# Two token runs 1024 apart on each core, narrow sliding tiles, values weighed in f32, and low parts on VectorE

### What is the reference?

```python
def fox_mixer(q, k, v, log_f):          # 8 heads of 64
    F = jnp.cumsum(log_f, axis=1)
    s = q @ k.T * 64 ** -0.5 + (F[:, None] - F[None, :])
    s = where(key position <= query position, s, -inf)
    return softmax(s) @ v

def layer(x):                           # x: 2048 tokens x 1024
    h = rmsnorm(x, pre_attn_g)
    qa, ka, va, qb, kb, vb, f = split(h @ w_in)
    # 8 query heads, 2 key heads; a query sees its chunk of 64 tokens and the
    # chunk before it, with a bias by distance and one sink a head
    out_a = swa_sink_mixer(qa, ka, va, sinks, rel_table)
    out_b = fox_mixer(qb, kb, vb, log_sigmoid(f + forget_b))
    x = x + rmsnorm(concat(out_a, out_b) @ w_out, post_attn_g)
    h = rmsnorm(x, pre_ffn_g)
    u = h @ w_up                        # 2 x 2816 columns
    c = conv_b + sum over i in 0..2 of (u shifted by 2 - i tokens) * conv_w[i]
    a, g = split(c)
    y = (gelu_tanh(a) * g) @ w_down
    return x + rmsnorm(y, post_ffn_g)
```

### What does the change do?

A core's 256 tokens become two runs of 128, 1024 tokens apart, each with its own halo of two (260 columns in all, 130 a run). The sequence is laid out so that the first run ends at key tile 7 and the second at key tile 15; the key tiles 8 to 15 are thus seen by the second run alone, and the forgetting scores, their rough maxima, the exponentials and the weighing are 130 columns wide there. The sliding heads make, for each run, a tile of its own 128 keys by 128 queries and one of the 128 keys before by 66 queries. The values are no longer split: weights and values stay plain f32, and one plain f32 matmul weighs a tile where three rounded ones did. The own projections take 512 tokens of x for 384. The rough forgetting scores use 128 rows, half of them zero, for 64. In the MLP VectorE makes all low parts and GpSimd none, ScalarE makes the first tap, `w_down` follows three steps behind instead of two, and a fourth bank takes up-projections. The key parts of the `kv` stage are split by ScalarE (high) and VectorE (low) instead of VectorE and GpSimd. The core of the diff:

```diff
...
+SPLIT = True
 OWN = S // CORES
 HALO = 2
-Q = OWN + HALO
-Q0 = S - Q
-WIN = 384
-W0 = S - WIN
-WT = WIN // P
-QW = Q0 - W0
+PARTS_OF_OWN = 2
+QC = P + HALO
+Q = PARTS_OF_OWN * QC
 NT = S // P
 BLK = 256
 NB = S // BLK
+WIN = PARTS_OF_OWN * BLK
+WT = WIN // P
+HALF = NT // 2
+ENDS = (HALF - 1, NT - 1)
+OWN_BLOCKS = (NB // 2 - 1, NB - 1)
+NEAR = P // 2 + HALO
+BAND = P + NEAR
...
+def halves(tile, n=QC):
+
+    return tile.rearrange("p (c n) -> p c n", c=PARTS_OF_OWN, n=n)
+
+
+def queries(tile):
+
+    return halves(tile, BLK)[:, :, BLK - QC:]
+
+
+def owned(tile):
+
+    return halves(tile)[:, :, HALO:]
...
-                        i = three_passes(nc, ps[:, u % 3, 0:n], wh[:, k], wl[:, k], x_hi[:, k, WIN - n:], x_lo[:, k, WIN - n:],
-                                         k == 0, k == KD - 1)
+                        if u < 2:
+                            i = three_passes(nc, ps[:, u % 3], wh[:, k], wl[:, k], x_hi[:, k], x_lo[:, k], k == 0, k == KD - 1)
+                        else:
+                            i = three_passes(nc, halves(ps[:, u % 3, 0:Q]), wh[:, k], wl[:, k], queries(x_hi[:, k]), queries(x_lo[:, k]),
+                                             k == 0, k == KD - 1)
...
+NEAR_ENDS = tuple(t for last in ENDS for t in (last - 1, last))
+
+
+def causal_part(nc, c, out, t):
+
+    if t in ENDS:
+        return nc.tensor.matmul(out[:, 0:QC], c["eye"][:], c["causal"][:, 0:QC], start=False, stop=True)
+    return nc.tensor.matmul(out[:, 0:HALO], c["eye"][:], c["causal"][:, QC:QC + HALO], start=False, stop=True)
...
-    FIRST_QUARTER, HEAD_QUARTERS = 13, 30
-    AT = {"R": (0, 1, 2), "T": (7,), "C": (11,), "S": (16, 17, 18), "O": (23, 24, 25), "D": (27, 29, 30)}
+    FIRST_QUARTER, HEAD_QUARTERS = 13, 28
+    AT = {"R": (0,), "T": (4,), "C": (8,), "S": (12,), "O": (18,), "D": (22, 23, 25)}
...
+        BANDS = PARTS_OF_OWN * BAND
+        band = lambda tile: tile.rearrange("p (c n) -> p c n", c=PARTS_OF_OWN)
+        near_keys = lambda c: slice(c * BLK, c * BLK + P)
+        own_keys = lambda c: slice(c * BLK + P, (c + 1) * BLK)
+        own_queries = lambda c: slice(c * QC + HALO, (c + 1) * QC)
+        near_queries = lambda c: slice(c * QC, c * QC + NEAR)
+
+
+        seen_by = lambda t: slice(0 if t < HALF else QC, Q)
...
                 def score(h, t):
-                    keys = slice(t * P, (t + 1) * P)
-                    out = bank(TURN["S", h, t])[:, 0:Q]
+                    out = bank(TURN["S", h, t])
 
                     pe.wait_ge(side_read, TURN["C", h, 0] + 1)
-                    nc.tensor.matmul(out, win["k_hh"][:, head_kv(h), keys], q_hl[:, h % 2], start=True, stop=False)
-                    nc.tensor.matmul(out, win["k_l1"][:, head_kv(h), keys], q_h1[:, h % 2], start=False, stop=True).then_inc(side, 1)
+                    for e in range(PARTS_OF_OWN):
+                        for keys, cols, at, n in ((own_keys(e), own_queries(e), 0, P), (near_keys(e), near_queries(e), P, NEAR)):
+                            scores = out[:, e * BAND + at:e * BAND + at + n]
+                            nc.tensor.matmul(scores, win["k_hh"][:, head_kv(h), keys], q_hl[:, h % 2, cols], start=True, stop=False)
+                            i = nc.tensor.matmul(scores, win["k_l1"][:, head_kv(h), keys], q_h1[:, h % 2, cols], start=False, stop=True)
+                    i.then_inc(side, 1)
 
                 def output(h, t):
-                    out = ps_o[:, 0:Q]
-                    if t == 0:
-                        if h:
-                            pe.wait_ge(o_done, h)
-                        pe.wait_ge(sink_split, h + 1)
-                        nc.tensor.matmul(out, sink_w[:], sink_hi[:], start=True, stop=False)
-                        nc.tensor.matmul(out, sink_w[:], sink_lo[:], start=False, stop=False)
-                    pe.wait_ge(p_lo_done, h * WT + t + 1)
-                    nc.tensor.matmul(out, win["v_hi"][:, t, head_kv(h)], p_hi[:, t], start=False, stop=False)
-                    nc.tensor.matmul(out[0:HD], win["v_lo"][:, t, head_kv(h)], p_hi[:, t], start=False, stop=False)
-                    i = nc.tensor.matmul(out, win["v_hi"][:, t, head_kv(h)], p_lo[:, t], start=False, stop=t == WT - 1)
-                    if t == WT - 1:
-                        i.then_inc(weighted, 1)
+                    if h:
+                        pe.wait_ge(o_done, h)
+                    pe.wait_ge(sink_exp, h + 1)
+                    nc.tensor.matmul(ps_o[:, 0:Q], sink_w[:], sink_e[:], start=True, stop=False)
+                    pe.wait_ge(exp_done, h + 1)
+                    for e in range(PARTS_OF_OWN):
+                        nc.tensor.matmul(ps_o[:, own_queries(e)], win["v"][:, 2 * e + 1, head_kv(h)], prob[:, e, 0:P], start=False, stop=False)
+                        i = nc.tensor.matmul(ps_o[:, near_queries(e)], win["v"][:, 2 * e, head_kv(h)], prob[:, e, P:BAND], start=False,
+                                             stop=e + 1 == PARTS_OF_OWN)
+                    i.then_inc(weighted, 1)
...
                 def fox_rough(h, t):
                     b = t // TB
-                    pe.wait_ge(fox_q_in, 16)
+                    pe.wait_ge(fox_q_in, 32)
                     pe.wait_ge(k_hi_done, b * 2 + h // 4 + 1)
-                    out = bank(TURN["X", h, t])[:, 0:Q]
-                    masked = t >= NT - WT
-                    i = nc.tensor.matmul(out, k_hi[half_of(h), b % 2, h // 2, t % TB * P:(t % TB + 1) * P], fox_q[half_of(h), h // 2],
-                                         start=True, stop=not masked)
-                    if masked:
-                        i = nc.tensor.matmul(out, c["eye"][:], c["causal"][:, t - NT + WT], start=False, stop=True)
+                    cols = seen_by(t)
+                    out = bank(TURN["X", h, t])
+                    i = nc.tensor.matmul(out[:, 0:Q - cols.start], k_hi[:, b % 2, h // 2, t % TB * P:(t % TB + 1) * P], fox_q[:, h, cols],
+                                         start=True, stop=t not in NEAR_ENDS)
+                    if t in NEAR_ENDS:
+                        i = causal_part(nc, c, out, t)
                     i.then_inc(side, 1)
...
-    RING = 11
-    LAG = 7
+    RING = 8
+    LAG = 4
...
                 def score(u):
                     h, t = HEAD_TILES[u]
                     keys = slice(t * P, (t + 1) * P)
+                    cols = seen_by(t)
                     if t == 0:
                         pe.wait_ge(row_done, h + 1)
                         if h:
                             pe.wait_ge(placed, 16 * 6)
                         else:
                             pe.wait_ge(first_in, 16 * 6)
-                    if t == (0 if h else NT // 2):
+                    if t == (0 if h else HALF):
                         pe.wait_ge(k_in[h % 2], h // 2 * 48 + 48)
                     if u >= BANKS:
                         pe.wait_ge(exp_done, u - BANKS + 1)
-                    out = ps_s[:, u % BANKS, 0:Q]
-                    masked = t >= NT - WT
-                    nc.tensor.matmul(out, k_hh[:, h % 2, keys], q_hl[:, h], start=True, stop=False)
-                    i = nc.tensor.matmul(out, k_l1[0:HD + 1, h % 2, keys], q_h1[:, h], start=False, stop=not masked)
-                    if masked:
-                        i = nc.tensor.matmul(out, c["eye"][:], c["causal"][:, t - NT + WT], start=False, stop=True)
+                    out = ps_s[:, u % BANKS]
+                    scores = out[:, 0:Q - cols.start]
+                    nc.tensor.matmul(scores, k_hh[:, h % 2, keys], q_hl[:, h, cols], start=True, stop=False)
+                    i = nc.tensor.matmul(scores, k_l1[0:HD + 1, h % 2, keys], q_h1[:, h, cols], start=False, stop=t not in NEAR_ENDS)
+                    if t in NEAR_ENDS:
+                        i = causal_part(nc, c, out, t)
                     i.then_inc(scored, 1)
 
                 def weigh(u):
                     h, t = HEAD_TILES[u]
-                    out = ps_o[:, h % 2, 0:Q]
-                    if t % (NT // 2) == 0:
-                        pe.wait_ge(v_lo_done, 2 * h + t // (NT // 2) + 1)
+                    cols = seen_by(t)
+                    if t % HALF == 0:
+                        pe.wait_ge(v_in[h // 2 % 2][t // HALF], h // 4 * 16 + 16)
                     if t == 0:
+                        pe.wait_ge(made, 5)
                         if h >= 2:
                             pe.wait_ge(o_done, h - 1)
-                    pe.wait_ge(hi_done, u + 1)
-                    nc.tensor.matmul(out, v_hi[:, h % 2, t], p_hi[:, u % RING], start=t == 0, stop=False)
-                    nc.tensor.matmul(out[0:HD], v_lo[:, h % 2, t], p_hi[:, u % RING], start=False, stop=False)
-                    d, p = lo_before(u + 1)
-                    if by_dve(u):
-                        pe.wait_ge(lo_dve, d)
-                    else:
-                        pe.wait_ge(lo_pool, p)
```

(121 more changed lines are left out.)

499 lines of the change are left out of this document (204 added, 295 removed).

### What does the profiler show before the change?

How to read it: one execution, slowest core, us unless ns; L and a number is a source line. 1 busy time by engine, 2 the same in 40 slices (tenths; PEclk the granted TensorE clock), 3 DMA queues, 4 the chain that set the end, 5 groups by cost and what they waited for, 6 DMA issues and landing times. The chain is left out here.

```text
span 858.8 us, 16490 instructions; the slowest of 8 cores (836.9 to 858.8 us)
## 1 busy us (share of the span) xinstructions
PE 708.0 (82%) x4761; PEld 639.5 (74%) x4761; DVE 568.8 (66%) x1030; ACT 293.9 (34%) x531; POOL 323.7 (38%) x299
## 2 busy tenths in 40 slices
PE   4664799999899999999955988968598888988872
PEld 4664698878787878888745877758588888988872
DVE  4865346555666575764644999964677777777775
ACT  5523222212222222212033665646523333333322
POOL 1220122212131222222144777765525555555531
PEclk9866687877899989999857999979799999999996
DMA  8674522221313223111189887146224444444401
GB/s 248 198 185 113 142 87 66 87 66 38 115 51 103 59 94 115 39 47 42 50 181 227 207 189 178 30 147 200 76 87 155 153 148 148 148 148 150 161 10 49
DMA packets 49694, 101.60 MB, mean 118 GB/s; under 512 B 4840, under 2 KB 31848, under 8 KB 47240
## 3 DMA queue, kind: packets, MB, share of 16 engines
q1 hardware_dynamic: 47192, 97.65, 39.6%
q10 hardware_dynamic: 2416, 2.90, 1.2%
HBM read 84.06 MB, written 16.47 MB: 117 GB/s over the span
## 5 line engine op out<-in xcount | busy, mean ns | idle before, releaser
L1492 POOL TENSOR_TENSOR all_parts<-all_raw,all_parts 128x1024 fp32r<-128x1024 f32 x48 | 133.2, 2793 | 115.5 <-ACT all_parts L1560 115.5
L139 PE MATMUL mlp_units<-mlp_h_hi,all_parts 128*128 128x258 f32 x344 | 100.9, 293 | 39.3 <-DVE mlp_u L1683 27.0
L1027 PE MATMUL kv_v<-all_parts,kv_x_hi 128*128 128x260 f32 x512 | 97.0, 315 | 12.0 <-DVE kv_x_lo L826 11.6
L139 PEld LDWEIGHTS mlp_units<-mlp_h_hi,all_parts 128*128 128x128 f32 x344 | 66.2, 192 | 43.7 <-issue 43.4
L140 PE MATMUL mlp_units<-mlp_h_lo,all_parts 128*128 128x258 f32 x344 | 98.6, 287 | 0.0
L141 PE MATMUL mlp_units<-mlp_h_hi,all_parts 128*128 128x258 f32 x344 | 98.3, 286 | 0.0
L1247 POOL TENSOR_TENSOR fox_p_lo<-fox_prob,fox_p_hi 128x258 fp32r<-128x258 f32 x96 | 80.2, 855 | 44.7 <-DVE fox_p_hi L1324 27.7
L963 DVE SCALAR_TENSOR_TENSOR attention_fox_top<-kv_steps,kv_negF,attention_fox_top 128x258 f32<-128x258 f32 x120 | 57.4, 482 | 58.9 <-PE kv_steps L1119 50.8
L1027 PEld LDWEIGHTS kv_v<-all_parts,kv_x_hi 128*128 128x128 f32 x512 | 76.8, 208 | 20.5 <-issue 13.5
L139 PE MATMUL kv_k<-kv_x_hi,all_parts 128*128 128x256 f32 x256 | 85.3, 333 | 0.0
L1492 DVE TENSOR_TENSOR all_parts<-all_raw,all_parts 128x1024 fp32r<-128x1024 f32 x25 | 57.5, 2300 | 30.7 <-ACT all_parts L1560 30.6
(11 more groups left out here) (235 smaller groups left out, 1846.6 us busy)
## 6 DMA issues: line engine op xcount, KB each, us to landing
all_raw<-w_a SPq DMA_DIRECT2D x22, 512.0 KB, 4.2
all_raw<-w_g SPq DMA_DIRECT2D x22, 512.0 KB, 3.6
all_raw<-w_down SPq DMA_DIRECT2D x22, 512.0 KB, 4.4
all_parts<-k_parts SPq DMA_DIRECT2D x21, 512.0 KB, 8.0
all_raw<-xT SPq DMA_DIRECT2D x8, 1024.0 KB, 6.0
all_raw<-w_own SPq DMA_DIRECT2D x10, 512.0 KB, 9.9
v_all<-all_raw SPq DMA_DIRECT2D x16, 260.0 KB, 2.0
k_parts<-kv_k_hi SPq DMA_DIRECT2D x16, 256.0 KB, 2.1
```

The lines of the kernel that those rows point to most:

```text
L139: nc.tensor.matmul(out, w_hi, x_hi, start=start, stop=False)
L1027: i = nc.tensor.matmul(ps_v[:, e, 0:VH], x[:, b % 2, k, t * P:(t + 1) * P], w[:, k, e * VH:(e + 1) * VH], start=first, stop=last)
L1492: return vector.tensor_tensor(w_lo[n % PARTS], raw[:, n % RAWS], w_hi[n % PARTS].bitcast(F32), ALU.subtract)
```

### How long did it take before?

| what | us |
|---|---|
| median of 3 runs | 850.82 |
| lowest, highest | 850.28, 853.45 |
| span of the profiled execution (slowest core, 0) | 858.8 |
| spans of the 8 cores in it | 836.9 to 858.8 |
| TensorE busy | 708.0 (82%) |
| VectorE busy | 568.8 (66%) |
| ScalarE busy | 293.9 (34%) |
| GpSimd busy | 323.7 (38%) |

### What happened to the run time?

Change in run time: -1.0%.

| | before | after |
|---|---|---|
| median, us | 855.83 (20 runs, those of the first table among them) | 845.89 (20 runs) |
| ratio to before, 95% interval | | 0.9895 [0.9873, 0.9917] |
| span of the profiled execution, slowest core | 858.8 (core 0) | 843.5 (core 2) |
| spans of the 8 cores in it | 836.9 to 858.8 | 827.4 to 843.5 |
| TensorE, VectorE, ScalarE, GpSimd busy | 708.0, 568.8, 293.9, 323.7 | 660.3, 441.0, 303.6, 57.9 |

The change makes the kernel 1.05% faster, about 9 us; 55 us were forecast. The busy time per stage says where the forecast broke.

The account below looks back on a forecast made before the run. No single bound: TensorE nearly always busy except in the MLP, where it waits. Savings of 28 (MLP) + 8 (ahead of it) + 18 (forgetting attention) + 15 (keys, values) - 6 (first stage) = 63 us, less some for clock: 795 us, range 765 to 825.

Parts of the forecast that it names:

- the two largest terms of the sum: Whole kernel: 28 us saved in the MLP and 18 us in forgetting attention, of 63 us summed.
- The MLP, forecast 25 to 30 us shorter: MLP: with one gate more of slack and a fourth bank, most of TensorE's 41 us idle goes.
- the step from "no engine is full" to "TensorE bounds": MLP gate: VectorE needs 7.3 us, TensorE 9.0 us, against 10.9 us of span; most TensorE idle time should go.
- The strongest way to slower: MLP lows keep 2300 ns on VectorE, 234 us of work, longer chain; f32 weighing saves nothing: 862 us; slower 0.04.
- Forgetting attention, forecast 18 us shorter: Forgetting attention: 64 of 128 tiles are 130 columns wide, about 11 us of work, 18 us with fewer waits.
- the waits would get fewer: Forgetting attention: fewer waits raise the saving from about 11 us of work to 18 us.
- The price of plain f32 weighing: Forgetting attention: two records, 390 against 286 ns, each streaming about twice as long; two cost slightly more than three rounded.
- the work saved: Forgetting attention: about 11 us of work saved, from the 64 tiles of 128 that are 130 columns wide.
- Keys and values, forecast 12 to 18 us shorter: Keys and values: 128 rough scores become full-row, 100 ns less each, half narrow; 12 to 18 us with narrower bands.
- The first stage: First stage: it pays for 512 instead of 384 columns of x, 6 us lost.
- the stretch ahead of the MLP: Ahead of the MLP: about 8 us saved.
- The allowance for a lower clock from a denser TensorE: Whole kernel: some of the 63 us lost to a lower clock, 0.87 in the dense stage against 0.96.

### Why was the prediction wrong?

It forecast 795 us (765 to 825), a gain of 55 us. The kernel got 1.05% faster (interval 0.8 to 1.3%), 9 us. The direction was right, but by luck: the two largest terms of the sum, the MLP and forgetting attention, came out with the wrong sign, and a third, keys and values, was far too small and covered for them.

**The MLP, forecast 25 to 30 us shorter, became 27 us longer (232 to 259 us): the main cause.** The prediction added up each engine's work for a gate (one step of the MLP's loop), found VectorE at 7.3 us below TensorE's 9.0 us, and took it that most of TensorE's idle time would go. The work was right: a low part (the rest that a weight leaves when its rounded high part is taken away) did fall from 2300 to 1225 ns, and VectorE's busy time in the stage fell from 169 to 155 us. What failed is the step from "no engine is full" to "TensorE bounds". The change moved the first tap to ScalarE and put it ahead of the high parts, and with all low parts on VectorE that closed a ring over two queues: low part, read of the bank, tap, high part, next low part, twice a gate. The change also moved the third high part of a gate behind the gelu and the split of the product, which closes the ring a third time; the gate took 11.5 us in all. With ScalarE's high parts put ahead of the taps and of the gelu, and nothing else changed, the MLP took 198 us and the kernel 782.4 us, 8.1% less than before and 60 us less than as changed. With the tap back on VectorE, which gives VectorE more work but leaves the third high part where the change put it, the MLP took 229 us and the kernel 814.6 us. So about half of what the order costs goes through the tap, and the loss is in the order of ScalarE's queue, not in anybody's load. Whether the ring would also have closed with part of the low parts still on GpSimd was not run. The strongest way to slower that the prediction named, low parts staying at 2300 ns, did not happen; it spoke of a longer chain round each gate only beside those 2300 ns, and the ring that did the harm was not among its rivals.

**Forgetting attention, forecast 18 us shorter, became 14 us longer (123 to 137 us).** The prediction counted columns and took it that the waits would get fewer; that is the step that failed. TensorE's waits for keys went from 14.4 to 25.7 us and those for maxima from 4.6 to 13.8 us. The trace has the reasons: the load of the next values stands in the queue behind the weighing of head 1 (and 3) and ahead of the keys of the next head, so TensorE waits for keys at heads 3 and 5; and the row of maxima is asked for two tiles earlier than before, while VectorE is still bound to the head before, six waits of about 2.3 us where there were six of 0.8 us or less. The granted clock went from 0.93 to 0.80 with them. With the values behind the keys the stage took 127 us and the kernel 835 us; with the row later as well, 103 us and 817.7 us. That is 20 us below the kernel before, about the 18 us forecast, and 34 us of waits and slow clock lay on top in the changed kernel. The 18 us were met in part by luck. It is not quite like for like, as this run has the row later than the kernel before had it, and so not that kernel's 4.6 us of waits for maxima. The price of plain f32 weighing, two records for slightly more than three rounded matmuls, was about right: the rows that the prediction cited, 390 ns a record against 286, don't show that a record streams twice as long, but the distances between starts in the changed kernel give an estimate of 0.44 us a full-width tile against 0.36 us for three rounded matmuls, 0.08 us on 64 tiles or about 5 us. But the work saved was forecast too high: a tile came every 0.60 us before and comes every 0.45 us at 130 columns now, 10 us on the other 64 tiles, so about 5 us net by this estimate where the prediction had 11. How the rest of the 20 us divides stays open. No run prices the plain f32 weighing: with one rounded matmul in its place the granted clock sank to 0.52 and the stage stayed at 137 us.

**Keys and values, forecast 12 to 18 us shorter, became 54 us shorter on the slowest core.** The mechanism, rough scores over 64 rows made full-row, was named, and mis-sized: 100 ns each was read from the mean duration of the instruction itself. The distance between the starts of its neighbours is the price, since TensorE's matmuls overlap: with the 64 rows put back alone the kernel gave back 33 us, 0.26 us for each of the 128. Most of the other 21 us seems to be the clock of the slowest core, 0.86 before and 0.91 after: on core 3, at 0.94, the stage took 326 us before, 34 us more than the 292 after. The narrower tiles, which the prediction counted among its 12 to 18 us, left little that these runs show.

**The small terms.** The first stage was forecast 6 us longer for its wider x and took 2 us more (94 to 96); the stretch ahead of the MLP was forecast about 8 us shorter and took 4 us less (47 to 43). The allowance for a lower clock from a denser TensorE isn't borne out: in the MLP with TensorE busy 99% of the time (the high parts put first) the clock was granted at 0.97, and in forgetting attention of the changed kernel it was low where TensorE waited: 0.61 from 400 to 410 us, when TensorE did nothing, against 0.87 from 420 to 430 us, when it was busy throughout. Why it was 0.86 for the keys and values of core 0 before, and 0.94 on core 3, stays open. The Trainium skill, TensorE: Matmul & The Clock Gate, section "HAM oscillation — how this bites in real kernels", tells of a kernel whose waits for DMA between bursts of matmuls send the clock down again and again; the 0.80 with 39.5 us of waits for keys and maxima, and 0.88 with 18.5 us, agree.

Together, on the profiled cores: 2 - 54 + 14 - 4 + 27 = -15 us, which is 843.5 - 858.8. The ratio of the timed runs makes it 9 us; the core read for the kernel before had the lowest clock of its eight, 0.886.

### What carries over to other kernels?

When work moves between engines, write down each engine's queue for one turn of the loop and look for a ring: a producer that stands behind a consumer of the engine it feeds. Sums of busy time don't show it; the sign in a profile is two engines that each wait for the other, two or three times in every turn here, while neither is full. In an in-order queue, what could run now must not stand behind what has to wait: the high parts belonged ahead of the taps, and in the queue of loads the keys of the next head ahead of values that had to wait for a free buffer. And price a matmul by the distance between the starts of its neighbours, not by its own duration.

### What did the runs show of the hardware?

- A matmul over 64 rows between full-row ones cost 0.26 us more than a full-row one with half its rows zero (128 of them: 33 us), and a 65-row one nothing visible (its follower started 0.12 to 0.13 us later, as behind a full-row one). A matmul with 64 output rows instead of 128 cost nothing visible either: 0.12 us to its forerunner and to its follower.
- The same elementwise instruction of 1024 columns on VectorE took 2300 ns on average beside GpSimd and 1225 ns without it. The first tap, 256 columns, took 1050 ns on average in the kernel before and 414 ns with GpSimd idle, but the average hides two kinds: the median before was 406 ns, the longest 2519. One that started at 712.10 us ended at 713.88, 0.15 us behind two low parts of GpSimd that ended at 713.73. The other two taps, with the same columns, took 471 to 480 ns throughout.
- In forgetting attention fewer passes at the same waits brought the granted clock from 0.80 to 0.52 and no time; the removal of 21 us of waits at the same passes brought it to 0.88 and 34 us. In the MLP a TensorE that was busy 99% of the time had 0.97.
